# Adding the last residual on TensorE while the rows are turned, with the residual loaded whole

**Profiler page.** One profiled execution on the slowest core, in us unless ns is written; L12 is line 12 of the kernel. 1 busy time (PEld: TensorE's weight loads), 2 busy tenths in 40 slices (PEclk: granted clock), 3 DMA queues, 4 the chain that ended last, 5 costly groups with the idle time before them and its releaser, 6 DMA issues. The chain is left out here.

```text
span 2722.8 us, 54912 instructions
## 1 busy us (share of the span) xinstructions
PE 2599.2 (95%) x21522; PEld 2500.6 (92%) x21522; DVE 1836.3 (67%) x3111; ACT 1151.7 (42%) x2236; POOL 610.1 (22%) x455
## 2 busy tenths in 40 slices
PE   8999989899999999999898999997999999999997
PEld 7999978799999999999797888886999999999996
DVE  4067458568777777576843776766687777775766
ACT  5325634444323233443523665664443232334433
POOL 1122123100655453000001122110006554530000
PEclk9999979999999999999998999998999999999998
DMA  5111121132222322743512222225322223227433
GB/s 190 45 43 33 39 64 34 44 107 86 97 102 73 116 101 85 238 117 91 157 47 66 71 79 72 68 85 190 106 86 97 102 73 116 101 85 238 117 90 126
DMA packets 222699, 263.95 MB, mean 97 GB/s; under 512 B 15109, under 2 KB 173573, under 8 KB 222432
## 3 DMA queue, kind: packets, MB, share of 16 engines
q1 hardware_dynamic: 222516, 261.44, 30.3%
HBM read 190.00 MB, written 71.67 MB: 96 GB/s over the span
## 5 line engine op out<-in xcount | busy, mean ns | idle before, releaser
L1725 DVE TENSOR_TENSOR acc<-acc,ps 128x516 f32<-128x516 f32 x180 | 120.7, 688 | 117.4 <-PE ps L1379 117.1
L2442 PE MATMUL ps<-mix_in0hi,in0wh 128*128 128x344 f32 x600 | 196.6, 328 | 2.7 <-DVE mix_in0lo L2272 2.3
L2442 PE MATMUL ps<-mix_in0lo,in0wh 128*128 128x344 f32 x600 | 192.3, 320 | 0.0
L2442 PE MATMUL ps<-mix_in0hi,in0wl 128*128 128x344 f32 x600 | 192.2, 320 | 0.0
L3799 PE MATMUL ps<-midhi,at_wh 128*128 128x344 f32 x384 | 133.1, 347 | 14.5 <-ACT at_vin L3977 6.9
L1290 POOL TENSOR_TENSOR rest1wl<-wraw,rest1wh 128x512 fp32r<-128x512 f32 x78 | 108.6, 1405 | 159.7 <-ACT rest1wh L1001 159.7
L1290 POOL TENSOR_TENSOR rest0wl<-wraw,rest0wh 128x512 fp32r<-128x512 f32 x78 | 108.4, 1402 | 159.7 <-ACT rest0wh L1001 159.7
L3799 PE MATMUL ps<-midhi,at_wl 128*128 128x344 f32 x384 | 124.7, 325 | 0.0
L3799 PE MATMUL ps<-midlo,at_wh 128*128 128x344 f32 x384 | 124.6, 325 | 0.0
L4143 DVE CUSTOM_DVE_ANT_0 at_s<-ps,sqsum 128x256 f32<-128x256 f32 (+7 forms) x128 | 91.9, 752 | 44.8 <-PE ps L3842 44.7
L1446 PE MATMUL ps<-rest0wh 128*128 128x258 f32 x560 | 114.2, 285 | 5.5 <-DVE rest0wl L1801 3.4
(11 more groups left out here) (658 smaller groups left out, 8523.9 us busy)
## 6 DMA issues: line engine op xcount, KB each, us to landing
wraw<-in_w_ffn_gate SPq DMA_DIRECT2D x22, 1024.0 KB, 5.8
wraw<-in_w_ffn_up SPq DMA_DIRECT2D x22, 1024.0 KB
wraw<-x_scratch SPq DMA_DIRECT2D x96, 172.0 KB, 3.1
wraw<-ffn0b_rows SPq DMA_DIRECT2D x53, 258.0 KB, 2.8
wraw<-ffn1b_rows SPq DMA_DIRECT2D x53, 258.0 KB, 2.8
x_scratch<-acc SPq DMA_DIRECT2D x72, 172.0 KB, 3.1
wraw<-in_w_in_even SPq DMA_DIRECT2D x24, 512.0 KB, 3.9
wraw<-in_w_in_odd SPq DMA_DIRECT2D x24, 512.0 KB, 4.7
```

Of the source, the lines that this page charges most:

```text
L1725: dve.tensor_tensor(two(out), two(a), pair(p), ALU.add).then_inc(taken, 1)
L2442: ins = pe.matmul(bank(n, c), w[n % 2][:, k, :], cut(h[:, k, :], c), start=first and m == 0, stop=final and m == 2)
```

**Timings so far.**

| what | value |
|---|---|
| median of 3 runs | 2717.68 us |
| profiled execution, own time | 2724.63 us |
| its span in the profile | 2722.8 us |
| busy share: TensorE / VectorE / ScalarE / GpSimd | 95% / 67% / 42% / 22% |

**Reference program.**

```python
f, buf_new = conv_ffn(h, w_ffn_gate[layer], w_ffn_up[layer], w_ffn_conv[layer], b_ffn_conv[layer], w_ffn_down[layer], buf0)
x = x + rmsnorm(f, norm_ffn_post[layer])     # y = f * rsqrt(mean(f * f) + EPS) * gain, added to x
...
return (y_p, y_s, ...)                       # y_prompt (1, 1024, 1024), y_sample (8, 1, 1024)
```

**Patch.**

`end_renew` of the closing stage becomes one operation (acc times gain times norm). The residual is loaded in 8 transfers of 128x1032 into memory that the down projection has left, as soon as its last split is done, and each block is turned by two products into the same PSUM columns: the residual's block and `acc`'s block, each as the standing operand, with the unit matrix as the moving one. The transposes, the loads by pieces and the addition on VectorE are gone.

```diff
+            x_whole = lambda k: again[:, TOK * k:TOK * k + TOK]
...
+                sp.wait_ge(step_lo, 2 * NSTEP)
                 if queries is not None:
-                    sp.wait_ge(step_lo, 2 * NSTEP)
                     sp.wait_ge(lo_d, 1)
                     queries.first(sp)
+                if closing is not None:
+                    for k in range(KD):
+                        sp.dma_start(x_whole(k), xs[k]).then_inc(x_in[k % 4], 16)
...
                 if closing is not None:
-                    for n in range(4, 16):
-                        load_end_x(n)
...
-                    for t in range(5, NCHUNK):
+                    for t in range(NCHUNK):
                         store_y(t)
...
+                def turned_sum(dst, k, first, end):
+
+                    pe.matmul(dst, x_whole(k)[:, first:end], T.ident, start=True, stop=False)
+                    return pe.matmul(dst, T.acc[:, k, first:end], T.ident, start=False, stop=True)
+
                 def turn_out(c, tiles):
...
                         for t in tiles:
-                            ins = pe.transpose(T.ps[:, 2 * (t % 3) + k // 4, P * (k % 4):P * (k % 4) + P],
-                                               T.acc[:, k, P * t:P * t + P], T.ident)
+                            ins = turned_sum(T.ps[:, 2 * (t % 3) + k // 4, P * (k % 4):P * (k % 4) + P], k, P * t, P * t + P)
...
                         if c == 2:
-                            ins = pe.transpose(T.ps[0:SAMPLES, 6 + k // 4, P * (k % 4):P * (k % 4) + P],
-                                               T.acc[:, k, PROMPT:TOK], T.ident)
+                            ins = turned_sum(T.ps[0:SAMPLES, 6 + k // 4, P * (k % 4):P * (k % 4) + P], k, PROMPT, TOK)
...
                 if closing is not None:
                     pe.wait_ge(moved, 2 * NX)
+                    for r in range(4):
+                        pe.wait_ge(x_in[r], 16 * (NX // 4 + 2))
                     turn_out(0, (0, 1))
...
                     x = cut(T.acc, k, c)
+                    if closing is not None:
+                        dve.scalar_tensor_tensor(out=x, in0=x, scalar=T.gain[:, k, end_row:end_row + 1], in1=end_rstd[c],
+                                                 op0=ALU.mult, op1=ALU.mult).then_inc(x_new, 1)
+                        return
                     dve.tensor_tensor(x, x, end_rstd[c], ALU.mult).then_inc(x_norm, 1)
```

More of the change, by code:

```diff
@@ L847, in _ @@
                 sp.wait_ge(out_done, 80)
-                for n in range(4):
-                    load_end_x(n)
                 if queries is not None:
+                    for n in range(4):
+                        load_end_x(n)
                     for m in range(4, KD):
@@ L1095, in end_root @@
                     if c == 2:
-                        act.wait_ge(x_norm, NX + KD)
+                        act.wait_ge(*((x_norm, NX + KD) if closing is None else (x_new, NX + KD)))
                     rsqrt_of(act, steps, end_rstd[c], end_post[c], 1.0 / D, T.eps[:]).then_inc(rooted1, 1)
```

**Outcome.** New time over old: 1.0067, so slower.

The kernel became slower: 2738.26 us (median of 6 runs) against 2718.73 us for the kernel before (6 runs, the three of before among them), a ratio of 1.0067 with a 95% interval of 1.0056 to 1.0079, so 19.5 us. In a second series on one chip it was 2738.17 against 2719.80 us, 1.0068 (1.0054 to 1.0081).

The account below looks back on a forecast made before the run. TensorE was taken to become the bound: 2695.5 + 6.9 + 2.1 + 10.3 + 2.9 + 13.8 + 1.6 = 2733.1 against 2714.65, 18.4 us later with the same tail; forecast 2736 us, range 2731 to 2743.

Parts of the forecast that it names:

- An f32 product against the unit matrix: Closing stage on TensorE: two instructions of 0.11 us each, so one transpose becomes two products, four instructions, 0.43 us.
- The first two groups: Blocks turned first on TensorE in the closing stage: 16 blocks in 6.9 us, then 24 in 10.3 us.
- TensorE's waits for ScalarE: Between the groups of turned blocks: waits for ScalarE's evictions stay, about 2.1 and 2.9 us.
- The third group: Last blocks turned on TensorE in the closing stage: 32 blocks in 13.8 us.
- The term for the clock: Start of the third group, after TensorE's wait for evictions: half clock, allowed 1.6 us.
- Turning: Start of TensorE's turning in the closing stage: about 1.6 us sooner, near 2695.5 us.
- VectorE's saving: Closing stage: one of VectorE's two operations goes, some 0.5 us a block, mostly lost to waiting.
- the tail behind them: Eviction and stores after the last turned blocks, to the span's end: 8.1 us, the same as before.
- The rival that the product runs as one instruction: TensorE's turning: at 0.11 us a product, groups take 3.4, 5.1, 6.9 us; about 2719 us; no separate chance given.

**Why the forecast of a loss was right.**

The kernel took 2738.3 us, 19.5 us more than before, because TensorE turns each 128x128 block of the closing stage with four instructions of 0.11 us where one transpose of 0.11 us had done: 72 blocks x 3 x 0.11 us = 23.8 us more, on an engine that then sets the end. With one, two, three and four such instructions a block, all else of the changed kernel kept, the time was 2713.8, 2723.2, 2728.4 and 2738.3 us (with one and two, the residual is not added). The step from the first to the last is 24.5 us; the loss against the kernel before is smaller, because the kernel with one transpose lies 5.9 us below it.

Point by point, with what was forecast:

- An f32 product against the unit matrix was taken for two instructions of 0.11 us, from a norm sum of the same stretch that ran as two instructions of 0.29 us over 344 columns. Right: the trace of the changed kernel has 144 instructions of the residual's line for 72 blocks, and a block starts every 0.45 us. On that: the Trainium skill, in "FP8 and Floating Point Precision", section "TensorE Precision Notes", says that a true FP32 product takes four passes through the array. The trace agrees: 0.29 us for 344 columns is two cycles of 2.4 GHz a column, in each of two instructions.
- The first two groups, of 16 and 24 blocks, were sized at 6.9 and 10.3 us, and TensorE's waits for ScalarE behind them at 2.1 and 2.9 us: 9.0 and 13.2 us from a group's first product to the next group's. Right: 8.9 and 13.0 us were measured.
- The third group, of 32 blocks, was too small in the sum: 13.8 us and 1.6 us for half clock, 15.4 us, against 17.6 us from its first product to the end of the last tile's. The term for the clock was right: TensorE had stood idle for 2.05 us, then the granted clock was 0.57 between 2714.2 and 2718.0 us, and the first two rows of blocks took 3.4 and 2.3 us against 2.07 us for a later one, 1.5 us more. What the sum left out is the change between the tiles' blocks of 128 columns and the samples' of 8: 16 instructions of 0.11 us make 1.79 us and the row took 2.07 us, 2.2 us more over 8 rows. With the samples' products behind the tiles' the kernel took 2734.0 us, about 4 us less; there the samples' own 32 instructions left the tiles' path as well, so that run does not price the changes alone.
- Turning was forecast to begin near 2695.5 us, 1.6 us sooner than before (2697.37 less 1.6 would be 2695.8), by VectorE's saving on the three blocks ahead of the second norm sum (the products that add up the squares for a token's norm). The saving was right: the second norm sum followed the first in 10.57 us in the place of 12.21 us, 1.6 us less. But turning began at 2692.4 us, 3.1 us sooner than forecast, and here the forecast missed a step: it had not counted TensorE's clock as a part of VectorE's saving. Before, TensorE stood idle for 2.95 us ahead of the second norm sum, and the granted clock was 0.50 between 2685.4 and 2691.2 us; now it stood idle for 1.30 us and the clock stayed at 1.00. From the second norm sum to turning it took 9.1 us in the place of 12.0 us. Only 0.5 us is spread between executions, and eight further traces with one VectorE operation there show the same 9.1 us. With the residual loaded whole and VectorE's second operation kept, the idle time was 2.95 us and the clock fell again, so the loads by pieces were not its cause.
- That 2736 us came within 2.3 us of the 2738.3 us measured is in part luck: the two misses have opposite signs, 2.2 us too little in the third group and 3.1 us too late a start. The last tile's products were forecast to end at 2733.1 us in the trace's time, and ended at 2731.9 us; the tail behind them was taken for 8.1 us, and was 7.5 us. That the kernel would be slower does not hang on it: the three groups and their waits, without the start, come to 39.6 us from the first product to the last, against 17.3 us before.
- VectorE's saving was forecast to be mostly lost to waiting. Right: it finished its last block at 2698.6 us in the place of 2714.0 us, and then stood idle for 33 us. What the saving is worth when TensorE does not spend it is shown by the run with one transpose a block and no residual: 2713.8 us, 5.9 us below the kernel before, and 4.6 us below the kernel with the whole load and VectorE's second operation (2718.4 us).
- The rival that the product runs as one instruction is out by the trace. So are two that the forecast did not name. The whole load costs nothing that shows: with it alone, and the residual added on VectorE, the time was the same as before (ratio 0.9998, 0.9988 to 1.0008). And the waits between the groups are not the main part of the loss: turned tile by tile, with TensorE busy without a pause at full clock, the kernel still took 2730.5 us, 10 us more than before. About 8 us of the loss did go with that order, which also moved the samples and the last stores.

**What to carry to other kernels.**

Before work moves from one engine to another, price it in instructions of the engine that gets it: here an f32 product cost two where a transpose cost one, and the unit matrix got no discount. Move only as much as the receiving engine has idle time for, in the stretch where it is idle: with the products kept for 2 of the 8 tiles, the whole-loaded residual added on VectorE for the others, and the first five tiles turned one by one with the samples last, the kernel took 2715.4 us, 0.15% (0.04 to 0.25%) below the kernel before and 22.7 us below the changed one. How much of that the order of turning gave is not shown.

**What the runs showed of the hardware that was not expected.**

- VectorE and GpSimd can stand in each other's way. An operation of VectorE on two operands of 128x344 took 0.49 us where GpSimd was idle and 1.05 us while GpSimd ran additions of the same size, whose own time rose from 0.92 to 1.15 us. The Trainium skill, in "SBUF — State Buffer", section "Who interferes with whom", says that a VectorE instruction with two SBUF inputs contends with a GpSimd instruction that reads SBUF. The trace agrees that they contend. Strict turns would make 1.41 us a pair (0.49 + 0.92), and it took less, so the trace does not show turns.
- A change of the standing operand from 128 to 8 columns, or back, put 0.31 us between the starts of two products that otherwise follow in 0.23 us. Products that all had 8 columns followed in 0.22 us, so it is the change that costs.
- A change on VectorE moved TensorE's clock: with VectorE's second operation gone, TensorE stood idle for 1.30 us and not 2.95 us ahead of the second norm sum, and the granted clock between 2681 and 2697 us was 1.00 where it had been 0.79. That was worth 2.9 us ahead of turning in these two traces. In a third kernel, with the second operation kept and the residual loaded whole, the same 2.95 us of idle time were followed by a clock of 0.63 between 2685 and 2689 us.
